# Six modulation blocks of the second layer are computed during its attention instead of during the first layer's scans

### What does this kernel compute?

```python
def adaln(cvec, w, b):
    m = jax.nn.silu(cvec) @ w + b                     # w: (1024, 6 * 1024), per layer
    m = m.reshape(cvec.shape[:-1] + (1, 6, D_MODEL))
    return [m[..., i, :] for i in range(6)]
...
for l in range(DEPTH):
    m_ctx = adaln(c_ctx, w_mod[l], b_mod[l]); m_lat = adaln(c, w_mod[l], b_mod[l])
    h = modulate(rms_norm(x, norm1_g[l]), m[0], m[1])
    x = x + m[2] * mixer(h)
    x = x + m[5] * hier_moe(modulate(rms_norm(x, norm2_g[l]), m[3], m[4]))
```

### What does the change do?

The modulation blocks of layer 1 numbered 16 to 21 in the list of all 24 leave the fillers of the scans. Blocks 16 and 17 become the two late ones, in the place of 22 and 23. The six blocks 18 to 23 are hung behind the attention steps 1, 2, 6, 8, 14 and 20 of layer 1, each followed one step later by its `adt`. The order of loads through the ring follows: the loads of layer 0 are six fewer, and in layer 1 the order qc, kv, qd, kd, vd, out, out becomes qc, kv, qd, kd, 18, 19, 20, vd, 21, 22, out, 23, out. The scan's fillers are spread anew by the same helper.

```diff
-    *scans_with(project("fb") + MODS[13:15] + project("g") + MODS[15:22] + out_half(0, 1)[:5]),
+    *scans_with(project("fb") + MODS[13:15] + project("g") + MODS[15:16] + out_half(0, 1)[:5]),
...
-LATE_MODS = MODS[22:]
+LATE_MODS, ATTN_MODS = MODS[16:18], MODS[18:]
...
     for j in range(6):
         after[15 + 2 * j] = [gqa_half[j]]
+    for u, step in zip((1, 2, 6, 8, 14, 20), ATTN_MODS):
+        after[u] = after.get(u, []) + [step]
...
-STEPS1 = [*first_projections(), *attention(), *out_half(1, 1)]
+STEPS1 = turns_later([*first_projections(), *attention(), *out_half(1, 1)])
...
+                elif kind == "mod":
+                    modulation(*step[1:])          # ScalarE, steps of layer 1
...
+                elif kind == "adt":
+                    modulation(*step[1:])          # VectorE, steps of layer 1
...
+                elif kind == "mod":
+                    modulation(*step[1:])          # TensorE, steps of layer 1
+                elif kind == "adt":
+                    turn_modulation(*step[1:])
```

### Where does the old version spend its time?

One profiled execution on the slowest core, in us unless ns is written; L12 is line 12 of the kernel. 1 busy time (PEld: TensorE's weight loads), 2 busy tenths in 40 slices (PEclk: granted clock), 3 DMA queues, 4 the chain that ended last, 5 costly groups with the idle time before them and its releaser, 6 DMA issues.

```text
span 1255.5 us, 13330 instructions
## 1 busy us (share of the span) xinstructions
PE 1121.4 (89%) x5022; PEld 531.9 (42%) x5022; DVE 381.0 (30%) x974; ACT 310.1 (25%) x568; POOL 94.3 (8%) x164
## 2 busy tenths in 40 slices
PE   4898899999999679988999959989898599789998
PEld 1444455456455333333333334445554333233334
DVE  3331214244353521111111244544743511111113
ACT  4221110342422410010001145654663101000101
POOL 0020001001000011010101110000000101000110
PEclk9898999999999889999999979989998699999999
DMA  8786423522756917999959822212019499999974
GB/s 362 331 342 259 183 87 136 211 108 107 291 255 279 424 51 292 424 427 427 400 230 428 357 107 75 85 59 76 1 39 428 196 382 427 426 428 407 426 291 151
DMA packets 32982, 326.87 MB, mean 260 GB/s; under 512 B 6234, under 2 KB 7386, under 8 KB 15008
## 3 DMA queue, kind: packets, MB, share of 16 engines
q1 hardware_dynamic: 21744, 295.94, 57.0%
q0 software_dynamic: 11184, 30.19, 6.4%
HBM read 314.02 MB, written 22.28 MB: 268 GB/s over the span
## 4 chain that ended last, share of the span: by engine, by line
PE 70%; DMA 16%; DVE 6%; ACT 5%; issue 2%; POOL 0%; DVEq 0%; POOLq 0%; ACTq 0%
PE bank L1707 18%; PE bank L1620 11%; DMA arena<-in_moe 9%; PE bank L1612 9%; PE bank L1723 9%; PE bank L1907 6%; DMA ring<-in_proj 3%; PE bank L1597 2%; DMA arena<-y_rows 2%; PE bank L1829 2%; PE bank L1580 2%; PE bank L1668 1%; DMA h_rows<-hT 1%; PE bank L1764 1%; PE bank L1634 1%
## 5 line engine op out<-in xcount | busy, mean ns | idle before, releaser
L1707 PE MATMUL bank<-arena,cT 128*64 128x512 f32 x880 | 243.0, 606 | 6.6 <-DMA arena<-in_moe 6.6
L1620 PE MATMUL bank<-ring,hT 128*128 128x512 f32 x384 | 172.1, 604 | 4.3 <-ACT hT L765 4.3
L1707 PE MATMUL bank<-ring,cT 128*64 128x512 f32 x464 | 150.2, 609 | 8.5 <-DMA ring<-in_moe 5.1
L1707 PEld LDWEIGHTS bank<-arena,cT 128*64 128x64 f32 x880 | 78.5, 140 | 128.7 <-issue 128.0
L1723 PE MATMUL bank<-arena,hT 128*64 128x512 f32 x512 | 113.4, 595 | 12.3 <-ACT hT L824 9.6
L1612 PE MATMUL bank<-hT,ring 128*128 128x384 f32 x320 | 112.6, 513 | 11.1 <-DMA ring<-in_proj 8.6
L1620 PEld LDWEIGHTS bank<-ring,hT 128*128 128x128 f32 x384 | 73.2, 194 | 91.3 <-issue 89.7
L1368 DVE TENSOR_TENSOR hT<-bank,hT 128x512 f32<-128x512 f32 x21 | 14.5, 691 | 299.5 <-PE bank L1707 299.5
L1612 PEld LDWEIGHTS bank<-hT,ring 128*128 128x128 f32 x320 | 63.6, 201 | 57.3 <-DMA ring<-in_proj 11.8
L1907 PE MATMUL bank<-cT,ring 128*128 128x384 f32 x256 | 85.6, 491 | 0.0
L1707 PEld LDWEIGHTS bank<-ring,cT 128*64 128x64 f32 x464 | 48.4, 140 | 82.5 <-issue 82.5
(11 more groups left out here) (287 smaller groups left out, 1170.3 us busy)
## 6 DMA issues: line engine op xcount, KB each, us to landing
arena<-in_moe SPq DMA_DIRECT2D x66, 2048.0 KB, 20.8
ring<-in_proj SPq DMA_DIRECT2D x41, 2048.0 KB, 10.9
ring<-in_moe SPq DMA_DIRECT2D x30, 2048.0 KB, 21.3
y_rows<-cT POOLq DMA_DIRECT2D x12, 512.0 KB, 23.6
arena<-y_rows POOLq DMA_DIRECT2D x12, 512.0 KB, 6.4
h_rows<-hT POOLq DMA_DIRECT2D x6, 512.0 KB, 9.4
arena<-in_hyconst SPq DMA_DIRECT2D x1, 2432.0 KB, 15.3
xT<-in_x SPq DMA_DIRECT2D x1, 1536.0 KB, 11.3
```

What stands on the lines that cost most here:

```text
L1620: ins = mm(ps[:, :], src[:, k, P * i : P * i + P], w[:, k, :], start=k == 0, stop=k == KD - 1)
L1707: ins = mm(psum[kind][rows, :], mo["hS"][:, k, rows], w[side].rearrange("p (k n) -> p k n", k=KD)[:, k, :], start=k == 0, stop=k == KD - 1)
```

### How fast was the old version?

| | before |
|---|---|
| median of 3 runs (range) | 1259.34 us (1256.16 to 1260.46) |
| the profiled execution: its own time, its span | 1257.37 us, 1255.5 us |
| TensorE busy with matmuls | 1121.4 us, 89% of the span |
| VectorE, ScalarE busy | 381.0 us, 310.1 us |
| mean DMA rate over the span | 268 GB/s |
| matmuls of all modulation blocks (L1580), pieces and busy time | 384 pieces, 44.5 us |

### Did it help?

New time over old: 1.0068, so slower.

The changed kernel took 1268.05 us (median of 10 runs, 1262.58 to 1271.10) against 1259.14 us for the kernel before (10 runs beside it): a ratio of 1.0068 with a 95% interval of 1.0051 to 1.0085, or 8.9 us more. The forecast was 1261 us with a range up to 1268 us and "within 0.3%" as the likeliest case; the time came out at the upper edge of the range, and it was the case "slower by over 0.3%", to which the forecast gave 0.32.

A forecast was written before the change was run, and what follows sets the result against it. TensorE was taken to bound both scans and attention, though not equally. About 11 us saved in the scans against 13.5 us paid in the attention gave about +2 us: 1261 us, 8 times in 10 between 1253 and 1268 us.

The forecast's parts named there:

- within 0.3%: Whole kernel: the changed time stays within 0.3% of the kernel before; chance 0.43.
- slower by over 0.3%: Whole kernel: the changed kernel is slower by over 0.3%; chance 0.32.
- TensorE is the full engine in the scans: Scans: TensorE is busy 124.4 of 128 us, so whatever leaves them shortens them.
- a block is worth about 2.4 us there: Scans: two blocks take 3.64 us of matmuls, one turn about 0.6 us; a block costs about 2.4 us, six 14 us.
- I count 5 us of new waits, so the scans gain about 11 us: Scans: 14 us of work and about 2 us of waits leave, 5 us of new waits come; about 11 us gained.
- the sum itself: Whole kernel: 11 us saved in the scans and 13.5 us paid in the attention, about +2 us.
- the load of the third block: Attention: block 20 takes kd's slot, free one step before it is due; a stall of about 6.7 us.
- Another 0.8 us: Attention: vd, now coming through the ring behind block 20, stalls for 0.8 us more.
- the filling of old waits in the attention: Attention: about 8 us of the moved work vanishes in waits already there, one of 2.08 us at the last block.
- The sum for the attention, 13.5 us: Attention: 14 us of work, less about 8 us hidden in waits, plus stalls of about 6.7 and 0.8 us; about 13.5 us growth.
- The way to the other side: Whole kernel: stall hides, sparse scans stay full; 14 to 16 us leave, about 6 to 8 return, giving 1251 us.

### Why was the prediction right and where it was wrong?

**The main cause.** The change made the kernel 8.9 us slower because the scans of layer 0 gave back only 2.7 of the 14 us of TensorE work that left them, while the attention of layer 1, to which the work went, grew by 11.8 us. The scans run in six units. In each, TensorE computes products, VectorE sums states behind them for 3.44 us, and the outputs on TensorE need these sums; a helper spreads other steps over such places as fillers (projection tiles, modulation blocks, output steps), so that TensorE has work meanwhile. With six fillers fewer the helper spread the rest so that some of these places stood empty or nearly so. TensorE's idle time in the scans rose from 3.6 to 11.9 us, and matmuls behind the waits ran slower for some 3 us more. With four of the remaining steps moved to other places of the scans, and nothing else changed, the scans shrank from 140.7 to 133.1 us and the kernel from 1268.05 to 1260.04 us; so placed, the scans give back 10.3 of the 14 us. With 17 us of useless TensorE work put back as fillers instead, the scans grew by only 3.1 us.

**Right: TensorE is the full engine in the scans, and a block is worth about 2.4 us there.** TensorE was busy 139.8 of 143.4 us, and its busy time fell by 11.1 us; the missing 3 us of the 14 are matmuls at a lower clock, 2.7 of them in one projection tile (6.56 us instead of 5.32) and the products of one unit (5.05 instead of 3.60).

**Wrong: the step "I count 5 us of new waits, so the scans gain about 11 us".** The forecast took 14 us of work and 2 us of old waits out of the scans and put 5 us of new waits in. The mechanism was named, but the term was mis-sized: the old waits did go, and 10.5 us of new ones came. The forecast saw the place with a single block between products and outputs (2.1 us measured) and the later wait for the scale of the heads (3.3 us, from 1.4). It missed two: behind the products of the third unit, where a projection tile had stood, the helper now places nothing, which cost 3.9 us; and another projection tile now falls ahead of the squares of the heads in the list, so that ScalarE copies that tile first and the heads come 2.6 us late. It also left out that matmuls behind a wait can be slower. Together that is 8.3 us more idle time and 3 us of slow matmuls, where 3 us net had been counted. That the measured time still lay at the edge of the range is owed to the width of the range; the sum itself said +2 us.

**Right: the load of the third block.** The weights pass through a ring of three slots, and the third block that now stands in the attention (number 20) takes the slot which a projection (kd) leaves only one attention step earlier. A stall of 6.7 us was forecast there, and 6.50 us were measured. Another 0.8 us, forecast at the projection behind it (vd), did not show. The Trainium skill, "DMA: Bandwidth & Descriptors", section "Rules for kernel authors", advises to issue a transfer early and to wait for it late; here a slot that comes free one attention step before its next block is due leaves no such room, and the 6.50 us are the price.

**Right in kind, somewhat off in size: the filling of old waits in the attention.** 8 us of waits on VectorE and ScalarE were to vanish behind the blocks; TensorE's idle time without the load fell from 13.4 to 7.6 us, so about 6. The sum for the attention, 13.5 us, came near the measured 11.8 us partly by luck: 2 us fewer of the waits were filled, but the 14 us of work added only 11.1 us of busy time (105.15 to 116.20), mostly since a projection tile that had run behind two waits for 9.33 us now took 7.03.

**The way to the other side was real, but needed more than the change.** The forecast named 1251 us for the case in which the scans stay full and the stall hides. With the scans refilled and the blocks placed so that the stalled load had more time, the kernel took 1255.79 us, 0.24% less than the kernel before (interval 0.07% to 0.40%). So the six blocks are not misplaced in the attention as such; the gain is far from 8 us all the same.

**Open.** How much the waits for loads cost in the whole. A placing that left 4.5 us of them instead of 6.5 was 4.9 us faster by its median, within the noise of the ratios, and 4.3 us faster on top of the refilled scans, clear of it; but its traced attention was only 2.2 us shorter, and in the second case not shorter at all, in an execution that took 4.8 us more than the median. A placing without any wait for the ring was not found; a first try only moved the waits (5.8 us) and gained nothing. So it is shown that TensorE stood still for the load, and not shown what the attention would take without that.

### What carries over to other kernels?

An engine that is 97% busy is not yet one whose work can be taken out for its full price: first look at which waits of the other engines that work stands in front of, place by place, and put what is left there. Where a helper spreads the steps, taking some out moves the others too. When a block enters a ring of few slots, read in the trace when its slot comes free and when the block is due; here a load needed 7.7 us from the request (842.04) to the first matmul on the new block (849.72). In lists that every engine walks in order, a filler also moves the copies of the engine that empties its bank, and those can delay a chain that TensorE will soon wait for.

### What did the runs show of the hardware that had not been expected?

A short wait of TensorE can cost twice. Granted clock (the last but two column) by short stretches of the kernel after: the first two lie around and behind a wait of 3.93 us for VectorE in the scans, the last is the matmuls of the third block in the attention, behind its wait of 6.50 us for a load:
```profile
301.00:305.00 4.00, 3.24 (x66) 2.59 (x67) 1.19 (x3) 0.00 (x0) 0.00 (x0) 0.76 0.02 4
305.00:309.00 4.00, 4.00 (x12) 2.33 (x11) 0.00 (x0) 0.00 (x0) 0.00 (x0) 0.82 0.00 0
...
849.70:853.00 3.30, 3.28 (x17) 0.63 (x17) 0.00 (x0) 0.00 (x0) 0.00 (x0) 0.56 1.00 427
```
Behind the long wait TensorE ran near the lower of its two levels, 1.2 instead of 2.4 GHz, for almost the whole block (3.33 instead of 1.92 us); behind the 3.93 us it was at the lower level for a part of the time, and the g tile took 6.56 instead of 5.32 us. The Trainium skill, "TensorE: Matmul & The Clock Gate", section "HAM oscillation — how this bites in real kernels", describes this for waits on DMA, behind which the next tile starts at the lower clock; the 3.33 us agree, and the scans show that waits on VectorE can do the same. It does not follow every wait. TensorE's timeline at the same place of the same list of steps, first in the kernel after, then in a kernel whose scans are the same and only the blocks of the attention stand elsewhere:
```profile
355.77 0.66 PE L1948 MATMUL bank<-con,cT 128*128 128x128 f32 x4 [3.31 <-DVE cT L1455]
...
357.15 3.60 PE L1835 MATMUL bank<-arena 128*128 128x512 f32 x8
```
```profile
356.59 0.66 PE L1948 MATMUL bank<-con,cT 128*128 128x128 f32 x4 [3.31 <-DVE cT L1455]
...
358.07 5.20 PE L1835 MATMUL bank<-arena 128*128 128x512 f32 x8
```
The same wait of 3.31 us is followed by products of 3.60 us in one execution and of 5.20 us in the other. So a price for slow matmuls holds for the traced execution only. The kernel before had a case of slow matmuls too, in its attention, behind two waits of less than 2 us (TensorE's timeline):
```profile
824.82 0.33 PE L1881 MATMUL bank<-con,arena 128*128 128x128 f32 x1 [1.88 <-DVE arena L1524]
...
827.44 0.90 PE L1881 MATMUL bank<-con,arena 128*128 128x128 f32 x3 [1.64 <-DVE arena L1524]
...
828.56 9.33 PE L1620 MATMUL bank<-ring,hT 128*128 128x512 f32 x16
```
That projection tile took 9.33 us where the others take 7.03; in the changed kernel blocks stand in these two waits, and it takes 7.03.
